# A two-layer decoder step on eight cores: loads, memory keys and first mixer laid out as one pipeline over tiles

## What was changed

Three functions `front`, one per compute engine, and new orders for GpSimd and SyncE take the place of `load_x`, `mem_kv` and `mixer0`.

- Chunks come in the order sample, memory (2), pool state, then the prompt tile by tile. Tile 0 and layer 0's memory keys are done ahead; then `tile(ti)` for ti = 0..4 (tiles 4, 0, 1, 2, 3) runs eight steps m. Step m holds the projection chunk m of tile ti, squares and norm of the next tile, pooling, memory and output chunks of the tile before, and the loading of the tile after next. Layer 1's memory keys stand in ti = 1, m = 4 to 7.
- The sample's memory is `slot0(s)`, 18 small steps, at the places of `SLOT0`: 4 in ti = 2, 6 in ti = 3, 6 in ti = 4, two behind. Slot s turns pair s's keys, scores pair s-1, and makes values of pair s-2. Keys and values have three buffers each, scores and values one bank. The sample's output is projected last.
- Banks have fixed rings: (0, 1) for the projection, (3,) for sums, (2, 4, 7) for chunks, scores, values, pooling and outputs, (5,) for turned sample keys, (6,) for sample scores.
- Heads are squared and scaled straight from PSUM (no `p_zm` copies). The warm-up matmuls are gone. The bf16 constants come by three VectorE copies instead of transfers.
- One buffer `m_w` holds w_mkv of layer 0, then of layer 1, then w_out takes the place. w_in is asked for at the start, w_out once the last layer-1 key product is there, the sample's first keys behind it.
- In both feed-forward parts the norms of tiles 0 and 1 are made beside the output projection; those of tiles 2, 3 and 4 in the first block, behind the matmuls of tiles 0, 1 and 2. w_gu is asked for ahead of w_down, from the last input projection on (layer 1: from the last attention bank on).

Its core, cut; the ScalarE and VectorE programs have the same steps in the same places:

```diff
 # TensorE
+        def mem_scores(i, h):
+            w = ps[("ip", 0, i, 4 + h)]
+            e.wait_ge(w.free, w.n + 1)
+            for mc in range(2):
+                u = ps.take(("ms", 0, i, h, mc), G0)
+                if u.n:
+                    e.wait_ge(u.free, u.n)
+                e.matmul(u.t[:, :], lhsT=mkT[0][:, h, mc * 128:(mc + 1) * 128], rhs=p_qm[:, h, :], start=True, stop=True).then_inc(u.full, 1)
+
+        def mem_values(i, h):
+            for mc in range(2):
+                w = ps[("ms", 0, i, h, mc)]
+                e.wait_ge(w.free, w.n + 1)
+            for what in range(2):
+                u = ps.take(("mD" if what == 0 else "mN", 0, i, h), G0)
+                if u.n:
+                    e.wait_ge(u.free, u.n)
                 for mc in range(2):
+                    mm = e.matmul(u.t[:, :], lhsT=ones_b if what == 0 else mvb[0][:, mc, h * 128:(h + 1) * 128],
+                                  rhs=p_Pm[h % 2][:, mc, :], start=(mc == 0), stop=(mc == 1))
+                mm.then_inc(u.full, 1)
+
+        def out_chunk(i, c):
+            if c == 0 and i != 4:
+                for w in (ps[("pl", i, 3)], ps[("mN", 0, i, 3)]):
+                    e.wait_ge(w.free, w.n + 1)
+            if c == 0 and i == 4:
+                w = ps[("s0",)]
+                e.wait_ge(w.free, w.n + 1)
+            project(("op", 0, i, c), TILES[i][1], p_wout, cat if i < 4 else cat4, G0)
+
+        def slot0(s):
+
+            if 0 <= s - 2 < BPC:
+                b = s - 2
+                e.wait_ge(d_mvs[b % 3], 16 * (b // 3 + 1))
+                e.wait_ge(s_p0, b + 1)
+                if b:
+                    e.wait_ge(s_o0, b)
+                t = ps[("s0",)].t
+                P = p_Pms[b % 2]
+                for h in range(4):
+                    for mc in range(2):
+                        o = (mc * 4 + h) * 8
+                        e.matmul(t[:, 64 + h * 8:72 + h * 8], lhsT=p_mvs[b % 3][:, mc, h * 128:(h + 1) * 128], rhs=P[:, o:o + 8],
+                                 start=(mc == 0), stop=(mc == 1), skip_group_check=True)
                 for mc in range(2):
+                    mm = e.matmul(t[:, 96:128], lhsT=ones_b, rhs=P[:, mc * 32:(mc + 1) * 32], start=(mc == 0), stop=(mc == 1), skip_group_check=True)
+                mm.then_inc(s_v0, 1)
+            if 0 <= s - 1 < BPC:
+                b = s - 1
+                if b == 0:
+                    u = ps.take(("s0",), SN0, fills=0)
+                    assert u.n == 0
+                    w = ps[("ip", 0, 4, 7)]
+                    e.wait_ge(w.free, w.n + 1)
+                else:
+                    e.wait_ge(s_p0, b)
+                w = ps[("sk", b)]
+                e.wait_ge(w.free, w.n + 1)
+                for mc in range(2):
+                    for h in range(4):
+                        o = (mc * 4 + h) * 8
+                        mm = e.matmul(ps[("s0",)].t[:, o:o + 8], lhsT=p_mksT[:, h, mc * 128:(mc + 1) * 128], rhs=cat4[:, 4 + h, b * 8:(b + 1) * 8], start=True, stop=True)
+                mm.then_inc(s_s0, 1)
+            if s < BPC:
+                e.wait_ge(d_mks[s % 3], 16 * (s // 3 + 1))
+                u = ps.take(("sk", s), KT0)
                 if u.n:
                     e.wait_ge(u.free, u.n)
                 for h in range(4):
                     for mc in range(2):
                         o = h * 256 + mc * 128
+                        mm = e.transpose(bfv(u.t)[:, o:o + 128], p_mks[s % 3][:, mc, h * 128:(h + 1) * 128], ident_b)
                 mm.then_inc(u.full, 1)
...
+        def tile(ti):
+            i = ORDER[ti]
+            n = TILES[i][1]
+            e.wait_ge(s_xn, 8 * (ti + 1))
+            if ti == 1:
+                e.wait_ge(d_wpl, 16)
+            if ti == 2:
+                e.wait_ge(d_wout[0], 32)
+            for m in range(8):
+                if m < 4 and ti >= 2:
+                    mem_scores(ORDER[ti - 1], m)
+                if 1 <= m <= 4 and ti < 4:
+                    for kk in (2 * m - 2, 2 * m - 1):
+                        norm_sum(("mix0", ORDER[ti + 1]), 512, kk, N0)
+                project(("ip", 0, i, m), n, p_win, p_X[ti % 2], Z0)
+                if m >= 5:
+                    head_sum("mix0", i, n, m - 1, N0)
+                if m < 4 and ti:
+                    pool_matmul(ORDER[ti - 1], m)
...
+                if m < 4 and ti >= 2:
+                    mem_values(ORDER[ti - 1], m)
+                if m >= 4 and ti >= 2:
+                    for c in (2 * m - 8, 2 * m - 7):
+                        out_chunk(ORDER[ti - 1], c)
+                if (ti, m) in SLOT0:
+                    slot0(SLOT0[(ti, m)])
+                if ti < 3 and m % 2:
+                    load_chunk(XQ[ti + 1][m // 2])
+            head_sum("mix0", i, n, 7, N0)
...
         def ffn(l):
-            for i in range(NT):
-                norm(("ffn%d" % l, i), TILES[i][1], 8, ones_b)
             blk = 0
...
+                        if blk == 0 and i + 2 < NT:
+                            for kk in range(8):
+                                norm_sum(("ffn%d" % l, i + 2), TILES[i + 2][1], kk, (7,))
 # ScalarE
+                        if blk == 0 and i + 2 < NT:
+                            w = last_hT("ffn%d" % l, i + 2)
+                            e.wait_ge(w.free, w.n + 1)
+                            for kk in range(8):
+                                square(hT[i + 2][:, kk, :], TILES[i + 2][1])
+                                if kk == 1:
+                                    for jj in range(2):
+                                        gate(l, blk, i, jj, k, prev)
+                                        k += 1
+                            norm_rs("ffn%d" % l, i + 2)
 # VectorE, one step of a tile
+                if m >= 5:
+                    query(i, m - 1)
+                if m >= 4 and ti >= 2:
+                    for c in (2 * m - 8, 2 * m - 7):
+                        add_out0(ORDER[ti - 1], c)
+                if m == 4:
+                    window16(i)
+                if m >= 4:
+                    pooled(ti, m - 4)
...
+                if m >= 5 and ti < 4:
+                    for kk in ((0, 1, 2), (3, 4, 5), (6, 7))[m - 5]:
+                        norm_chunk(ti + 1, kk)
+                if (ti, m) in SLOT0:
+                    slot0(SLOT0[(ti, m)])
 # GpSimd
+        def front():
+            load_sq(m_w, w_mkv[0], d_wm[0])
+            load_sq(p_win, w_in[0], d_win[0])
...
+            page_indices()
+            w = ps[("mkv", 0, 1, 1)]
+            e.wait_ge(w.full, w.nf + 1)
+            load_sq(m_w, w_mkv[1], d_wm[1])
+            windows(0)
+            windows(1)
+            w = ps[("mkv", 1, 1, 1)]
+            e.wait_ge(w.full, w.nf + 1)
+            load_sq(p_wout, w_out[0], d_wout[0])
+            e.wait_ge(s_mk, 20)
+            w = ps[("mkt", 1, 1)]
+            e.wait_ge(w.full, w.nf + 1)
+            e.wait_ge(d_mko, 64)
+            e.wait_ge(d_mvo, 64)
+            for b in range(3):
+                load_keys(b)
+                load_values(b)
+            for ti in (2, 3, 4):
+                for m in range(8):
+                    if m == 4:
+                        windows(ti)
+                    if (ti, m) in SLOT0:
+                        s = SLOT0[(ti, m)]
+                        if s + 3 < BPC:
+                            load_keys(s + 3)
+                        if 3 <= s + 1 < BPC:
+                            load_values(s + 1)
```

More of the change, by code:

```diff
@@ new lines, in mem_probs @@
+        def mem_probs(i, h):
+            if i == 0 and h < 2:
+                e.wait_ge(s_ze, ZE[("edge", 4)])
+            elif i or h >= 2:
+                w = ps[("mN", 0, i if h >= 2 else i - 1, (h + 2) % 4)]
+                e.wait_ge(w.full, w.nf + 1)
+            for mc in range(2):
+                u = ps[("ms", 0, i, h, mc)]
+                e.wait_ge(u.full, u.nf + 1)
+                e.activation(out=p_Pm[h % 2][:, mc, :], in_=u.t[:, :], func=AF.Exp, scale=RSQ128).then_inc(u.free, 1)
```

1422 lines of the change are left out of this document (733 added, 689 removed).

## The program it belongs to

```python
z = rmsnorm(h, g_mix[0]) @ w_in[0]                       # 1024 -> 1024
z_tok, z_mem = z[..., :512], z[..., 512:]
tok, st = pool_mix(pool_prev, z_tok, w_pool, scale)      # trailing means over 2, 4, 8, 16 rows, per group of 128
                                                         # channels, minus the row itself, then a 128x128 product
qm = rmsnorm(z_mem per head of 128, g_mem_q[0])          # 4 heads
mo = softmax(qm @ mem_k.T / sqrt(128)) @ mem_v           # 256 memory rows
h = h + concat([tok, mo]) @ w_out[0]
h = h + swiglu(rmsnorm(h, g_ffn[0]), w_gu[0], w_down[0]) # 1024 -> 2 x 2816 -> 1024
```

## Baseline

| | us |
|---|---|
| median of the runs (three, 2558.16 to 2593.13) | 2565.39 |
| the profiled execution | 2577.42 |
| span of its slowest core, 3 | 2575.8 |
| spans of the other cores | 2533.7 to 2562.9 |
| TensorE busy in the span | 1995.6 (77%) |
| VectorE, ScalarE, GpSimd busy | 1024.3, 741.3, 399.1 |
| first matmul of `ffn(0)` starts at | 635.68 |
| first matmul of `ffn(1)` starts at | 2053.96 |

### One profiled run, no edit

The page is one execution under the profiler, slowest core; times in us unless marked ns, Lnnn a source line. Parts: engine busy times, 40 slices in busy tenths (PEclk is TensorE's granted clock), DMA queues, the critical chain, the costliest instruction groups (busy, mean ns, idle before and its releaser), DMA issues.

```text
span 2575.8 us, 42049 instructions; the slowest of 8 cores (2533.7 to 2575.8 us)
## 1 busy us (share of the span) xinstructions
PE 1995.6 (77%) x13826; PEld 1013.1 (39%) x13826; DVE 1024.3 (40%) x2125; ACT 741.3 (29%) x1518; POOL 399.1 (15%) x459
## 2 busy tenths in 40 slices
PE   4423556567999999977777775777877799999998
PEld 3212312222444444433334332444444344444445
DVE  1320232235334424464544444444333533442445
ACT  1212233435110111023334554444545411011102
POOL 1012100001000000001233233333433100000000
PEclk6655678777999999977878886789888699999998
DMA  9147200006132134224767465766767513213103
GB/s 212 55 77 99 37 1 1 1 1 82 17 50 34 17 50 58 32 35 95 134 122 112 67 86 89 118 100 102 115 100 108 82 17 49 34 17 50 25 1 139
DMA packets 130982, 168.84 MB, mean 66 GB/s; under 512 B 12651, under 2 KB 74347, under 8 KB 130778
## 3 DMA queue, kind: packets, MB, share of 16 engines
q0 software_dynamic: 116048, 134.56, 36.6%
q1 hardware_dynamic: 14730, 31.61, 3.5%
HBM read 279.10 MB, written 20.51 MB: 116 GB/s over the span
## 4 chain that ended last, share of the span: by engine, by line
PE 65%; issue 9%; ACT 8%; DVE 8%; DMA 7%; POOL 1%; another core or an unknown queue 1%; DVEq 0%; ACTq 0%; POOLq 0%; SPq 0%
PE bank L668 25%; PE bank L682 13%; PE bank L520 9%; PE bank L790 3%; DMA p_mks<-cmk 2%; PE bank L917 2%; ACT sq L1015 2%; PE bank L712 2%; PE bank L475 2%; PE bank L931 1%; ACT PT L1397 1%; DMA stg<-xp 1%; DMA wpl<-w_pool 1%; PE bank L747 1%
## 5 line engine op out<-in xcount | busy, mean ns | idle before, releaser
L668 PE MATMUL bank<-xn,wgu 128*128 128x512 bf16 (+1 forms) x3520 | 652.5, 348 | 0.3 <-DVE xn L1439 0.2
L668 PEld LDWEIGHTS bank<-xn,wgu 128*128 128x128 bf16 x3520 | 316.1, 98 | 335.5 <-issue 5.2
L1220 ACT ACTIVATE sg<-bank 128x512 f32<-128x512 f32 (+1 forms) x220 | 117.4, 534 | 817.7 <-PE bank L668 817.7
L1650 DVE TENSOR_TENSOR aT<-bank,sg 128x512 bf16<-128x512 f32 (+1 forms) x220 | 134.6, 612 | 507.0 <-PE bank L668 503.7
L682 PE MATMUL bank<-aT,wdn 128*128 128x512 bf16 (+1 forms) x1760 | 333.2, 347 | 3.9 <-DVE hT L1659 3.7
L1659 DVE TENSOR_TENSOR hT<-bank,hT 128x512 f32<-128x512 f32 (+1 forms) x480 | 278.8, 608 | 59.3 <-PE bank L682 58.9
L682 PEld LDWEIGHTS bank<-aT,wdn 128*128 128x128 bf16 x1760 | 156.0, 98 | 179.4 <-issue 21.3
L1397 ACT ACTIVATE PT<-bank,biasJ 128x512 bf16<-128x512 f32 (+1 forms) x320 | 178.9, 617 | 60.1 <-PE bank L917 37.6
L2134 POOL DMA_INDIRECT Vg<-cv,idx x128 | 120.9, 944 | 433.8 <-PE bank L750 282.1
L931 PE MATMUL bank<-Vp,PT 128*128 128x65 bf16 x1088 | 94.8, 207 | 77.2 <-ACT PT L1397 31.1
L917 PE MATMUL bank<-qz,KTp 128*128 128x512 bf16 (+1 forms) x320 | 126.8, 406 | 15.3 <-DVE qz L1949 6.6
(11 more groups left out here) (248 smaller groups left out, 2169.7 us busy)
## 6 DMA issues: line engine op xcount, KB each, us to landing
wgu<-w_gu POOLq DMA_DIRECT2D x44, 512.0 KB, 11.2
wdn<-w_down POOLq DMA_DIRECT2D x10, 1024.0 KB, 10.7
stg<-xp SPq DMA_DIRECT2D x16, 512.0 KB, 9.3
y_p<-ystg SPq DMA_DIRECT2D x16, 512.0 KB, 4.0
m_wsq<-w_mkv POOLq DMA_DIRECT2D x4, 1024.0 KB, 34.0
p_mks<-cmk POOLq DMA_DIRECT2D x16, 256.0 KB, 4.0
p_mvs<-cmv POOLq DMA_DIRECT2D x16, 256.0 KB, 4.2
Kg<-cmk POOLq DMA_DIRECT2D x16, 256.0 KB
```

The source lines that it names most:

```text
L668: mm = e.matmul(u.t[:, 0:n], lhsT=ws[:, kk, what, jj * 128:(jj + 1) * 128], rhs=xn[i][:, kk, :], start=(kk == 0), stop=(kk == 7))
L1650: e.tensor_tensor(out=aT[i][:, 2 * jb + jj, :], in0=u.t[:, 0:n], in1=sg[(blk * 2 * NT + 2 * i + jj) % 2][:, 0:n], op=ALU.mult).then_inc(u. ...
```

## Expected

No engine is full in the 635 us before the dense part; engines take turns. First feed-forward matmul at 350 instead of 635.7 (-286), entries +14 and -13: -285 from 2577.4 gives 2292, less 12: 2280 us, range 2235 to 2340.

## On the chip

New time over old: 0.879, so faster.

The kernel after took 2257.5 us in the median of four runs (2249.5 to 2258.6), the kernel before 2561.8 beside it: a ratio of 0.879, 95% interval 0.875 to 0.882. The forecast was 2280, with a range of 2235 to 2340. The profiled execution took 2249.5 us (span 2247.9), where that of before took 2577.4: 328 us less, 285 were forecast.

The account below looks back on a forecast made before the run.

Parts of the forecast that it names:

- wait for w_out: Before the third turn TensorE waits for all of w_out's load, some 8 us uncovered; bounds 0 to 17.
- third, fourth, fifth turn: Prompt tile turns with the sample's small steps inside: 59, 57 and 55 us, TensorE busy 47, 45.6 and 44.
- tail: Behind the fifth turn: last tile's memory 16, pooling 3, small steps 3, wait 2.4, eight outputs 15.7, sample's outputs 4: 44 us.
- between the feed-forward parts: Stretch between the two layers' feed-forward parts, for which the forecast's sum had no term: 0 us.
- Rivals 4 and 5: Sample's memory stays in the open, +67, 2347 us, chance 0.02; lock-step of engines at low clock, 2690 us, chance 0.02.
- The overlap: TensorE's busy share of the third to fifth turns, taken as 0.80; bounds 0.66 (49 us more) to 1.0.
- rival 1: Turns overlap only as in the whole layer-1 query tile, 0.66: 49 us more, 2330 us, chance 0.24.
- Rival 2: Turns bound by TensorE, at its sums of 47, 45.6 and 44 us: 52 us less, 2230 us, chance 0.12.
- The start: Row chunks and layer 0's memory keys before the first turn: chunks as slow as before, keys 16 us, ending at 58 us.
- the eighth is turned at about 41: At the start, the eighth row chunk is turned on TensorE at about 41 us, ahead of layer 0's keys.
- Rival 3: GpSimd's window additions and VectorE exclude each other: six a tile, 1.06 us each, four tiles, +26, 2306 us, chance 0.06.
- Entries: Feed-forward first blocks: gaps of 4.6 us per 512 tile, 2.3 for the sample; 14 us per layer, layer 1 starting 27 earlier.

Follow-up runs that it names:

- e1: Kernel after with the previous tile's memory in one piece ahead of the eight steps, not a head per step; ratio to before 0.882.
- e6: Kernel after with VectorE's product of the previous tile's head placed ahead of its copy of projection chunk 1 or 3; ratio to before 0.870.
- e2: Kernel after without the sample's memory of layer 0: its 18 small steps and their 32 loads left out; ratio to before 0.875.
- e8: Kernel after with gains loaded ahead of the first rows and layer 0's memory products ahead of the last two row chunks; ratio to before 0.878.
- e9: Kernel after with layer 0's memory products and turns ahead of the last two row chunks, their stores ahead of two row loads; ratio to before 0.880.
- e11: Kernel after with GpSimd's window additions of the second, third and fourth prompt tile cut to 23 columns; ratio to before 0.881.
- e5: Kernel after with TensorE's wait for w_out moved from the third turn's start to its fifth step; ratio to before 0.873.
- e3: Kernel after with twelve more GpSimd additions behind the window additions of each of the four prompt tiles; ratio to before 0.885.
- e10: Kernel after with layer 1's memory keys and w_out's load two steps earlier, the load also ahead of GpSimd's window additions; ratio to before 0.883.

## Review

### Why the prediction was right, and where it missed

Everything here is of the slowest core's profile, as the prediction's sum was.

| step | forecast | measured |
|---|---|---|
| first turn starts | 58 | 65.8 |
| sample's turn | 23 | 21.7 |
| second turn | 46 | 43.7 |
| wait for w_out | 8 | 6.3 |
| third, fourth, fifth turn | 59, 57, 55 | 54.5, 49.2, 46.1 |
| TensorE busy in them | 47, 45.6, 44 | 47.0, 42.9, 42.4 |
| tail | 44 | 48.1 |
| first feed-forward matmul | 350 | 335.4 |
| layer 0's first block and rest | +14 | +11 |
| between the feed-forward parts | 0 | -17 |
| layer 1's entry, and the part | -27, +14 | -31, +9 |

**The mechanism held**: neighbouring tiles' steps fill each other's waits, the sample's memory disappears in them without waiting for keys, the clock stays up, TensorE waits once for w_out, and the entries show three gaps and their table loads. Rivals 4 and 5 fell with the first turn: no waits for keys, clock 0.95 to 1.00.

**The overlap was set too low.** It is the term that was mis-sized: 0.80 was taken, the turns show 0.86, 0.87 and 0.92 (busy over length). The three turns took 149.9 us instead of 171; at 0.80 their measured 132.2 us of work would have made 165, so the overlap is 15 of the 21 us. The other 6 are TensorE's work, 132 instead of 137, above all the small step, taken at 1.5 us where it keeps TensorE for 1.1. The forecast weighed the layer-1 stage, whose unshared memory part costs 17.6 us, and priced a head at 4 us. e1 shows that a head in one piece costs 2.6, so even rival 1's arrangement wouldn't have given 0.66 here: its fourth turn was 1.3 us longer and its fifth 1.1 shorter, not 12 longer each. Rival 1 rested on the price of a neighbour that differs in banks and in what stands beside it; which of these makes layer 1's memory slow wasn't tested. Rival 2 (turns at TensorE's sums) came near in the fifth turn alone, 46.1 us against its 44: e6 shows that 3.6 us a turn were an order on VectorE's queue, not TensorE's work, and e2 that six tenths of what TensorE is spared shortens the time.

**The start was set too early, by 8 us.** The keys took the 16 us forecast (49.9 to 65.8), so the term is "the eighth is turned at about 41": it was at 50.1. The pace behind it was set too fast to begin with, as the kernel before turned its eighth at 44.4:

```profile
42.41 1.94 PE L488 MATMUL bank<-cst,stg 128*128 128x128 f32 x8 [1.52 <-DMA stg<-xp]
```

(41 and 16 also make 57, not 58.) In after the first copies wait for the gains until 19.0 us and each later row load stands behind a turned chunk, but e8 took the first of these away and turned the second prompt chunk no earlier; what holds the rows back is open. e9 got 4 of these 8 us back at the first marker by order alone (6 at the first turn of core 3), so it wasn't transfer bandwidth alone.

**The tail was 4 us longer.** Its heads cost what was forecast: 16.7 us from the first head's sums to the last one's squares (292.30 to 308.96), 3.6 to 4.7 each, with waits of 1.2 to 1.6 for squares that stand behind its exponentials (L500 in the list of waits). Pooling, the two small steps and the last wait took 5.7 us, not 8.4. The mis-sized term is the eight outputs, 21.7 us instead of 15.7 (309.69 to 331.37):

```profile
309.69 3.23 PE L541 MATMUL bank<-cat,p_wout 128*128 128x512 bf16 x8
315.26 1.89 PE L541 MATMUL bank<-cat,p_wout 128*128 128x512 bf16 x8
319.98 3.28 PE L541 MATMUL bank<-cat,p_wout 128*128 128x512 bf16 x8 [2.61 <-DVE hT L1633]
```

One wait of 2.6 us for VectorE stands in them, and behind the heads' gaps and behind this wait eight matmuls took 3.2 and 3.3 us instead of 1.9: the granted clock was 0.84 over the outputs, TensorE's work in them 19.1 us.

**Rival 3 had the right mechanism and the wrong price.** The prediction gave it 26 us "if VectorE has no slack". On the rows above, norms with both inputs in SBUF stretch by 1.6 us per tile and GpSimd's additions with them, which agrees with the Trainium skill, page SBUF — State Buffer, section Who interferes with whom, on which pair of instructions contends. The same page of the Trainium skill, section SBUF: two separate sides, says that the first to start holds the way for its whole instruction and the other fully blocks; here both sides stretched in part (1.23 instead of 0.69 us, 1.32 instead of 1.06), less than a whole instruction of the other (1.06 or 0.69). In time it cost nothing that e11 could find at equal clock, since VectorE is busy for 20 to 30 us of a turn and the delay ends before its last norms.

**Between the feed-forward parts** 17 us fell away on core 3 that no step of the prediction names, though the same work stands there, with 16 sums more. In the profile of before, attention took core 3 406.7 us at a granted clock of 0.82, on the other cores 393 to 404; after, core 3 took 395.8 at 0.87. The stretch from layer 1's first key matmul to attention's last scores shrank from 835.9 to 815.0 us on core 3, but only from 807.5 to 804.8 in the median of the cores. So nearly all of it is that the profile of before is of its slowest core, which lost there, and in the median of the cores the forecast's 0 holds within 3 us. That is also why the medians of the runs (304 us apart) are nearer to the forecast's 285 than the two profiled executions (328). That the sum came near has luck in it too: the turns were 21 us shorter than forecast, start and tail 12 longer.

**Entries** were right within 5 us: gaps of 4.5, 4.6 and 2.7 where 4.6, 4.6 and 2.3 were forecast, the table loads of 1.28 hidden. The clock cost 1.5 us once: in layer 0 the 32 matmuls took 7.07 us behind the first gap and 8.54 behind the second.

### What to carry to other kernels

Price an interleaving by the work of its fullest engine plus what you can name in the queues, not by the overlap of a neighbouring stage; then look for the bank or buffer whose release stands behind an instruction that waits for something younger (e6: ten microseconds for two moved lines, e5: six for a moved wait). When a load, a store or a side job moves, read every instruction queued behind it on SyncE and GpSimd first: e3, e8 and e10 each lost 5 to 9 us to what stood behind. A slowed instruction isn't a slower kernel until the trace names someone who waits for it at the end of its stage.

### What was not expected of the hardware

- A VectorE instruction with both large inputs in SBUF and a GpSimd addition slow each other in part: 0.69 to 1.23 us against 1.06 to 1.32; a GpSimd addition of 23 columns took 0.54 instead of 0.22 beside such norms.
- A turn repeats to 0.02 us on cores with the same granted clock: in the kernel after "to 4th" is 49.30 to 49.32 us on seven cores at 1.00, and 50.99 on the one at 0.97.
- A row load issued at 2.44 us, beside the weights asked for from 1.6 on, let its transposes start at 13.95; issued at 1.51, ahead of them, at 8.05. In e8 the gains' two loads also stood ahead of it, so how much of the 5.9 us is its place against the weights isn't separated; on e9's core 3, with after's order, the transposes start at 7.18.
